# More raw weight slots, earlier, and the final norm's gain spread by TensorE

## The diff under test

- **Slots.** Two slots more stay to the end: `cst`, over masks that are dead once branch A's weights are made (joined at unit 86), and `out_raw`, where the attention's output had its place (joined at 139; that output moves to another dead tile). Eight more are lent early: the split tokens are laid out by halves, hi and lo of tokens 0 to 259 first, and when keys and values of the mixer are done (`used` of the last such unit), the first half is dead and holds eight raw slots from unit 63 on. They leave the ring again at units 71 (four), 97 (two) and 123 (two), when memory rows, the residual and the caches need the place. The units at which the older slots join move by a few, U_LATE from 173 to 170.
- **Waits that this adds.** POOL's loads of memory rows, residual and caches wait for the last split out of the lent slot under them.
- **Final norm.** POOL loads the 2048 gains as one row of 8 KB into partition 0 of `fn_bc`, in chunk 9 ahead of the second half's convolution. PE multiplies a column of ones by it, 512 gains at a time, in plain fp32: `gain_rows`, twice in down 8 (after its second and its sixth unit), twice in down 9. ACT copies each bank to `fn_bc` (`gain_out`).
- **End of ACT's and POOL's programs.** The square root's table is loaded ahead of the first `gain_out`. POOL's copies into `st_out` follow the convolution instead of preceding it. y leaves in three DMAs: prompt rows in two halves (SP, ACT), sample rows (SP).

```diff
 S_NORM, S_ZQ = S_EARLY + 2, S_EARLY + 4
-N_SLOTS = S_ZQ + 1
+S_CST, S_OUT = S_ZQ + 1, S_ZQ + 2
+N_SLOTS = S_OUT + 1
...
+U_OLD = U_AV - 3
+OLD_GONE = {U_AV + 5: range(4), U_AU + 23: (4, 5), U_WQ + 1: (6, 7)}
+U_CST = U_AV + 20
...
+U_MIXED = AT_OUT[3][7] + 21
+U_MORE = [U_MV + 25, U_MV + 30, U_MV + 33, U_MV + 38]
+U_KEYS, U_LATE = U_MV + 28, U_MV + 40
+OLD_SLOTS = list(range(S_MORE, S_MORE + MORE))
...
-        a_hi = at("a_hi", R_X, [P, KD, T], F32R)
-        a_lo = at("a_lo", R_X + XB, [P, KD, T], F32R)
+        a_all = at("a_all", R_X, [P, 2, 2, KD, TH], F32R)
+        a_hi, a_lo = a_all[:, :, 0, :, :], a_all[:, :, 1, :, :]
+        old_raw = at("old_raw", R_X, [P, MORE, UNIT])
...
+                elif n == U_OLD:
+                    sp.wait_ge(used, U_KV[-1][1] + 1)
...
+                elif n == U_CST:
+                    sp.wait_ge(wm_ready, 2)
...
             def memory_in(n):
                 pool.wait_ge(used, AT_AU[n] + 1)
+                pool.wait_ge(lo_ready, OLD_LAST[n] + 1)
...
-            pool.wait_ge(used, AT_AU[5] + 1)
+            pool.wait_ge(lo_ready, max(OLD_LAST[4], OLD_LAST[5]) + 1)
             for rows in ROW_PARTS:
                 pool.dma_start(x_tok[rows, :], ins["x_tok"][rows, :]).then_inc(xt_in, 16)
...
-                if c == NG - 1:
-                    pool.wait_ge(lo_ready, NORM_LAST + 1)
-                    for rows in ROW_PARTS:
-                        pool.dma_start(fn_bc[rows, :], ins["final_norm"].partition_broadcast(rows.stop - rows.start)).then_inc(fn_in, 16)
                 for k in range(2):
+                    if c == NG - 2 and k:
+                        pool.wait_ge(lo_ready, NORM_LAST + 1)
+                        pool.dma_start(fn_bc[0:1, :], ins["final_norm"].unsqueeze(0)).then_inc(fn_in, 16)
...
+            nc.scalar.activation(rsx[:, 2:3], cst[0:NQ, C_EPS:C_EPS + 1], ACT.Sqrt)
+            def gain_out(n):
+                act.wait_ge(ssq, 3 + n)
+                nc.scalar.activation(fn_bc[:, GW * n:GW * n + GW], ps[0:NQ, 4 + n, :], ACT.Copy).then_inc(y_gain, 1)
+            gain_out(0)
+            past(U_DN[NG - 3] + 5)
+            gain_out(1)
             past(U_DN[NG - 2] + 1)
             hidden_high(NG - 1)
-            nc.scalar.activation(rsx[:, 2:3], cst[0:NQ, C_EPS:C_EPS + 1], ACT.Sqrt)
+            gain_out(2)
+            past(U_DN[NG - 2] + 5)
+            gain_out(3)
...
+            def gain_rows(n):
+                if n == 0:
+                    pe.wait_ge(fn_in, 16)
+                if n < 2:
+                    pe.wait_ge(up_out, 2 * NG - 1 + n)
+                else:
+                    pe.wait_ge(ext_ready, 2 * NG - 3 + n)
+                nc.tensor.matmul(ps[0:NQ, 4 + n, :], cst[0:1, C_ONE:C_ONE + NQ], fn_bc[0:1, GW * n:GW * n + GW],
+                                 start=True, stop=True).then_inc(ssq, 1)
...
+                    if c == NG - 3:
+                        later.update({1: lambda: gain_rows(0), 5: lambda: gain_rows(1)})
+                    if c == NG - 2:
+                        later.update({1: lambda: gain_rows(2), 5: lambda: gain_rows(3)})
```

More of the change, by code:

```diff
@@ L148 @@
 KV_SLOTS = [S_LATE, S_LATE + 1]
[L149 to L155, removed]
+U_MIXED = AT_OUT[3][7] + 21
+U_MORE = [U_MV + 25, U_MV + 30, U_MV + 33, U_MV + 38]
+U_KEYS, U_LATE = U_MV + 28, U_MV + 40
+OLD_SLOTS = list(range(S_MORE, S_MORE + MORE))
+JOIN = {U_OLD: OLD_SLOTS, U_TOK: NORM_SLOTS + LENT_SLOTS[:1], U_SQM: LENT_SLOTS[1:], U_GATED: [S_EARLY + 1], U_SCALE: [S_MIXED + 2, S_MIXED + 3], U_EARLY: [S_EARLY],
+        U_VA: [S_ZQ], U_MIXED: [S_MIXED, S_MIXED + 1, S_OUT], U_CST: [S_CST], U_KEYS: [S_LATE, S_LATE + 2], U_LATE: [S_LATE + 1, S_LATE + 3]}
 for _q, _n in enumerate(U_MORE):
     JOIN[_n] = [S_MORE + _q, S_MORE + MORE // 2 + _q]
-SLOT, PREV = [], []
+SLOT, PREV, OLD_LAST = [], [], {}
 _ring = [(_s, -1) for _s in [*range(RAW), *KV_SLOTS]]
@@ L163 @@
         _ring = [_x for _x in _ring if _x[0] not in _gone]
+    if _n in OLD_GONE:
+        for _s in OLD_GONE[_n]:
+            OLD_LAST[_s] = max(_x[1] for _x in _ring if _x[0] == OLD_SLOTS[_s])
+            _ring = [_x for _x in _ring if _x[0] != OLD_SLOTS[_s]]
     if _n == U_FN:
@@ L525, in _ @@
                 elif n == U_MIXED:
+                    for k in range(2):
+                        sp.wait_ge(c_out[k], 32 * H // 2)
                     sp.wait_ge(used, AT_OUT[3][7] + 1)
+                elif n == U_CST:
+                    sp.wait_ge(wm_ready, 2)
                 elif n == U_EARLY:
@@ L542, in _ @@
                 unit(n)
[L543 to L547, removed]
+            for n in range(2):
+                sp.wait_ge(y_done[0], n + 1)
+                sp.wait_ge(y_done[1], n + 1)
+                if n:
+                    sp.dma_start(outs["y"][QS:NQ, :], fn_bc[QS:NQ, :]).then_inc(y_out, 16)
+                else:
+                    sp.dma_start(outs["y"][HALO:NPQ, 0:2 * GW], fn_bc[HALO:NPQ, 0:2 * GW]).then_inc(y_out, 16)
+            sp.wait_ge(y_out, 48)
         @block.gpsimd
@@ L727, in _ @@
                         act.wait_ge(x_in[n], 16)
-                nc.scalar.activation(a_hi[:, k, :], x_raw[:, k, :], ACT.Copy, scale=gain(V_MIX, k)).then_inc(act_hi, 1)
+                nc.scalar.activation(a_hi[:, :, k, :], two(x_raw[:, k, :]), ACT.Copy, scale=gain(V_MIX, k)).then_inc(act_hi, 1)
                 if k in SPLIT_AT:
@@ L982, in _ @@
                 nc.scalar.activation(y, y, ACT.Copy, scale=rsx[:, 2:3]).then_inc(y_done[n % 2], 1)
-            for n in range(2):
-                act.wait_ge(y_done[n], 2)
-            act.dma_start(outs["y"][QS:NQ, :], fn_bc[QS:NQ, :]).then_inc(y_out, 16)
+            act.wait_ge(y_done[0], 2)
+            act.wait_ge(y_done[1], 2)
+            act.dma_start(outs["y"][HALO:NPQ, 2 * GW:D], fn_bc[HALO:NPQ, 2 * GW:D]).then_inc(y_out, 16)
         @block.tensor
@@ L997, in still_block @@
                     for out, s, e in views:
-                        m = nc.tensor.matmul(out, w, a[:, k, s:e], start=first and t == 0, stop=last and t == 2)
+                        m = nc.tensor.matmul(out, w, tokens(a, k, s, e), start=first and t == 0, stop=last and t == 2)
                 return m
@@ L1015, in moving @@
                         for t, (a, w) in enumerate(((hi, w_h), (lo, w_h), (hi, w_l))):
-                            m = nc.tensor.matmul(out, a[:, k, s:e], w, start=first and b == 0 and t == 0,
+                            m = nc.tensor.matmul(out, tokens(a, k, s, e), w, start=first and b == 0 and t == 0,
                                                  stop=last and b == len(ks) - 1 and t == 2)
@@ L1842, in _ @@
             past(U_WQ + 7)
-            for k in range(2):
-                dve.wait_ge(c_out[k], 32 * H // 2)
-            nc.vector.memset(o_hi[:, :, NPQ:QS].bitcast(F32), 0.0)
-            nc.vector.memset(o_lo[:, :, NPQ:QS].bitcast(F32), 0.0)
             past(U_MV + 2)
```

57 lines of the change are left out of this document (38 added, 19 removed).

## The program it belongs to

```
x += W_out [A | B | C | D]( rms_norm(x) @ W_in )    four token mixers, 512 columns each
     A chunked gating, B trailing means, C mLSTM matrix memory, D short gated convolution
x += cross_attention( rms_norm(x), 256 memory rows )
x += ConvFFN( rms_norm(x) )       up to 2 x 5504, causal conv of width 3, silu gate, down to 2048
y  = rms_norm(x) * final_norm     final_norm: 2048 gains
```

## Where the time went without the edit

| | us |
|---|---|
| median of 2 runs | 776.2 (775.78 to 776.61) |
| the profiled execution | 771.82 |
| its span on the slowest core, core 7 | 770.0 |
| spans of the 8 cores | 765.2 to 770.0 |

### One profiled run, no edit

How to read it: one execution, slowest core, us unless ns; L and a number is a source line. 1 busy time by engine, 2 the same in 40 slices (tenths; PEclk the granted TensorE clock), 3 DMA queues, 4 the chain that set the end, 5 groups by cost and what they waited for, 6 DMA issues and landing times.

```text
span 770.0 us, 10399 instructions; the slowest of 8 cores (765.2 to 770.0 us)
## 1 busy us (share of the span) xinstructions
PE 736.2 (96%) x3861; PEld 518.7 (67%) x3861; DVE 633.7 (82%) x655; ACT 526.5 (68%) x646; POOL 272.7 (35%) x243
## 2 busy tenths in 40 slices
PE   3999999999999999999998999999999999999985
PEld 3999778887766866777655666656666666656643
DVE  3879875466598998764898999989999999998876
ACT  4935554344569767663796888878888888777675
POOL 1000000301011010000138859475775959453951
PEclk9999999999999999999999999999999999999998
DMA  8971866787899999999999999999999999999991
GB/s 256 331 229 63 249 188 196 221 253 193 248 266 299 338 337 328 334 332 330 328 339 337 327 337 323 337 330 330 340 331 336 326 338 321 338 334 319 316 328 34
DMA packets 62394, 224.12 MB, mean 291 GB/s; under 512 B 7613, under 2 KB 7691, under 8 KB 61808
## 3 DMA queue, kind: packets, MB, share of 16 engines
q1 hardware_dynamic: 59936, 216.91, 86.8%
q0 software_dynamic: 2256, 6.48, 3.2%
q10 hardware_dynamic: 152, 0.07, 0.1%
HBM read 221.95 MB, written 1.48 MB: 290 GB/s over the span
## 4 chain that ended last, share of the span: by engine, by line
PE 72%; DVE 11%; DMA 10%; ACT 4%; POOL 1%; issue 1%; SPq 0%; ACTq 0%; POOLq 0%
PE ps L1016 43%; PE ps L998 12%; PE ps L1426 9%; DVE w_lo L1470 9%; DMA w_raw<-in_wall 5%; DMA early_b<-in_wall 3%; PE ps L1029 2%; ACT w_hi L704 2%; DMA x_raw<-in_x 1%; PE ps L1040 1%; PE ps L1387 1%; PE ps L1190 1%; PE ps L1106 0%; PE ps L1218 0%; DVE rs_b L1483 0%
## 5 line engine op out<-in xcount | busy, mean ns | idle before, releaser
L1470 DVE TENSOR_TENSOR w_lo<-w_raw,w_hi 128x1024 fp32r<-128x1024 f32 (+1 forms) x154 | 196.6, 1297 | 43.5 <-ACT w_hi L704 41.5
L704 ACT ACTIVATE w_hi<-w_raw 128x1024 fp32r<-128x1024 f32 (+2 forms) x156 | 162.0, 1046 | 85.5 <-PE ps L1016 39.6
L1016 PE MATMUL ps<-w_hi,c_hi 128*74 128x512 f32 (+1 forms) x368 | 145.3, 395 | 5.3 <-DVE w_lo L1470 4.2
L1016 PE MATMUL ps<-w_hi,c_lo 128*74 128x512 f32 (+1 forms) x368 | 143.5, 390 | 0.0
L1016 PE MATMUL ps<-w_lo,c_hi 128*74 128x512 f32 (+1 forms) x368 | 143.3, 389 | 0.0
L1016 PEld LDWEIGHTS ps<-w_hi,c_hi 128*74 128x74 f32 x368 | 52.8, 143 | 43.6 <-DVE w_lo L1470 14.7
L1426 PE MATMUL ps<-w_hi,h_hi 128*74 128x512 f32 x172 | 68.7, 399 | 5.2 <-DVE w_lo L1470 5.1
L1016 PEld LDWEIGHTS ps<-w_lo,c_hi 128*74 128x74 f32 x368 | 52.7, 143 | 30.7 <-issue 0.6
L1016 PEld LDWEIGHTS ps<-w_hi,c_lo 128*74 128x74 f32 x368 | 53.0, 144 | 27.8 <-issue 0.4
L659 POOL COPY st_out<-ext 128x8 f32<-128x8 f32 (+1 forms) x22 | 30.6, 1389 | 111.2 <-ACT ext L941 110.9
L1426 PE MATMUL ps<-w_lo,h_hi 128*74 128x512 f32 x172 | 68.2, 397 | 0.0
(11 more groups left out here) (355 smaller groups left out, 1597.4 us busy)
## 6 DMA issues: line engine op xcount, KB each, us to landing
w_raw<-in_wall SPq DMA_DIRECT2D x150, 512.0 KB, 15.9
more_b<-in_wall SPq DMA_DIRECT2D x36, 512.0 KB, 18.5
more_a<-in_wall SPq DMA_DIRECT2D x35, 512.0 KB, 18.4
norm_raw<-in_wall SPq DMA_DIRECT2D x26, 512.0 KB, 17.9
row_raw<-in_wall SPq DMA_DIRECT2D x25, 512.0 KB, 18.7
mv_t<-in_wall SPq DMA_DIRECT2D x21, 512.0 KB, 15.8
y_raw<-in_wall SPq DMA_DIRECT2D x20, 512.0 KB, 17.9
mk_t<-in_wall SPq DMA_DIRECT2D x18, 512.0 KB, 13.7
```

What stands on the lines that cost most here:

```text
L704: nc.scalar.activation(dst, src, ACT.Copy).then_inc(hi_ready, 1)
L1016: m = nc.tensor.matmul(out, a[:, k, s:e], w, start=first and b == 0 and t == 0, stop=last and b == len(ks) - 1 and t == 2)
L1470: tt(w_lo[:, n % SP, 0:w], raw_of(n), w_hi[:, n % SP, 0:w], ALU.subtract).then_inc(lo_ready, 1)
```

## A guess before measuring

PE waits for the weight stream from 657 us; -12.1 waiting, +3.4 gain rows, -0.7 tail, +0.5 DVE make -8.9 from 771.8, so 762.9, moved by 4.4 to 767.3 us; range 762.5 to 774.

## On the chip

New time over old: 0.9929, so faster.

The changed kernel takes **773.52 us** in the median of 43 executions (764.46 to 814.01), the kernel before 776.47 (42 executions beside it); the ratio is **0.9929** [0.9905, 0.9952]. Executions in which one die lay more than 1% behind the other at a lower clock are not in the ratio. The forecast was 767.3, so the time lies in its range, 6.2 us above its point, and a change of 0.7% is within 2%.

A forecast was written before the change was run, and what follows sets the result against it.

The forecast's parts named there:

- X: How much earlier the weight stream comes by 260 us, kept afterwards; taken as 5.7 us from one slot's issue.
- the bound from the shares: Upper limit on the stream's lead, from its holes between unit 63's issue at 178.46 and 240 us: 6.5 us.
- The sum: PE's path walked from down 5 at its own pace, to 749.5; with the other terms -8.9 us, giving 762.9.
- the first rival: Lead not gained or kept: SP held or slots full in attention, PE still waits for the stream; 771.7, chance 0.17.
- The term of +3.4: Cost of four fp32 gain-row matmuls on PE in downs 8 and 9, 0.86 us each, where PE is the bound.
- The fourth rival: Gain rows hidden: PE waits for landings behind units 387 to 399 and the matmuls fill those waits; 763.9, chance 0.10.
- the third rival: POOL's load of the gains row comes late for down 8, stopping PE; 780.5 at 25 us of flight, chance 0.05.
- The wait of `h_hi` for `hid`: Before unit 401, 2.11 us of waiting for POOL, to shrink by reordering; already counted within the 12.1.
- -0.7: Tail behind PE's end: three stores of y by two engines instead of four; between 0 and -1.1 us.
- the second rival: DVE becomes the bound: its splits, slower beside POOL, pace PE in the last FFN cycles; some +3, 770.3, chance 0.15.
- a constant 4.4: Distance of the profiled execution, 771.8, below the runs' median, 776.2; added to 762.9 to give 767.3.
- the 12.1 us of waiting: PE's waiting behind 657 us, 749.5 against the measured 761.57, put to the stream and single events; expected to vanish.

The follow-up runs named there:

- e8: The changed kernel without the two lasting slots, the eight lent ones kept: ratio 0.9967 to the kernel before, 767.2 us on full-clock cores.
- e10: The changed kernel with each of PE's four gain rows multiplied out twice: ratio 0.9985 to the kernel before, 765.0 us on full-clock cores, 775.2 on pair cores.
- e6: The changed kernel with gains broadcast by SP's load behind the last weight unit, no gain rows on PE: ratio 0.9904 to the kernel before, 761.6 us on full-clock cores.
- e5: The changed kernel itself, without an edit, rerun as a measure: ratio 0.9917 to the kernel before, 761.8 us on full-clock cores, 771.8 on pair cores.
- batches 2 and 3: Two groups of follow-up runs, on chips where the kernel before takes 773.92 and 773.28 us.
- e1: The kernel before's slots and token layout, with the change's gain rows and new program end: ratio 0.9962 to the kernel before, 775.9 us on full-clock cores.
- e11: The changed kernel with SP's gains broadcast, no gain rows on PE, only POOL's first convolution tap: ratio 0.9917 to the kernel before, 760.8 us on full-clock cores.
- e7: The changed kernel with only the first convolution tap computed on POOL: ratio 0.9926 to the kernel before, 760.8 us on full-clock cores, 771.2 on pair cores.

## Afterwards

### Why the prediction was right and where it was wrong

**The bound, the lead and its use: right.** The stream was what PE waited for, the holes before 240 were closed, the lead was kept to the end, and ACT's waits for landings went from 7.0 to 26.6 us to 0 to 2.8. X was put at 5.7 with 6.5 as its bound, and came out at 6.3 to 6.8 by the bytes of the two windows: the bound from the shares was the better end. PE ended at 752.6 on core 0, where 752.9 to 753.5 stood, but that nearness is luck in part. The sum begins with down 5 at 600.52 and needs 152.4 to 153.0 from there. Core 0 began it at 595.74 and needed 156.8. Core 7, the core of the sum, needed 154.0 with PE alone on its chain:

```profile
595.95 5.53 PE ps L1486 x24
...
738.78 11.19 PE ps L1486 x48
750.00 0.70 DVE x_tok L1836
```

So PE's path was put 1.0 to 1.6 short, and the earlier start made it up. That start is no term of the sum, and it need not come from the change: in the profile before, too, the cores begin down 5 between 595.3 and 600.7.

**How the lead is kept: right in the outcome, thin in the reason.** "X stays as it is" was argued from a full stream; the ring's fullest place was left to the first rival, and the two slots more stood there as half a sentence, without a price. e8 has only these two less and loses 5.4: they are what held the lead, and the first rival lay that close.

**The rows of gains.** The term of +3.4 was of the right size: 0.86 each behind one another (e10: 3.44 expected by its trace, 3.3 measured). In place a row takes 1.00, the turn being the part left out. But the term counts in one direction only: adding four more costs all of it, taking the four out gives 0.2 (e6), since POOL's convolutions and the stream stand right behind PE. The fourth rival asked whether waits for landings hide the rows. With the rows in place there is next to no such wait (0 to 2.8 us of ACT's); with the rows out, landings are on the chain of four cores of eight and POOL on that of the others. That the end without rows would lie 3.4 lower, as the sum has it, is what did not come.

**The row's load: right.** Issued at 705.9 on core 0, it landed 5.9 us later, nearly the 6.2 of the earlier trace rows; the third rival is dead. The Trainium skill (SBUF — State Buffer, "SBUF: two separate sides") warns of such a load beside a DVE operation in a two-port mode. DVE's operations here are splits with two inputs, and the load came in time; how much of its 5.9 us was such a wait, no run shows. What the same section says of DVE and GpSimd, an exclusive lock for a whole instruction, the trace shows elsewhere, and more than that: POOL's copy of 8 columns took, on core 0 (ns, min/median/max),

```profile
L689 POOL COPY ext<-f_st x22: 187/1190/6782, 393.7 to 727.5; 128x8 f32<-128x8 f32 x20, 128x6 f32<-128x6 f32 x2
```

and the longest of them ended when DVE first stood still, for 0.25 us:

```profile
660.15 6.78 POOL L689 COPY ext<-f_st 128x8 f32<-128x8 f32 x1 [7.21 <-ACT ext L972]
...
667.12 1.64 DVE L1534 TENSOR_TENSOR w_lo<-vc,w_hi 128x1024 fp32r<-128x1024 f32 x1 [0.25 <-ACT w_hi L735]
```

It lay through six of DVE's splits and not through one, so here the trace goes beyond the page.

**POOL's order.** The wait of `h_hi` for `hid` was to shrink from 2.11; it is 3.3 on core 0. There it isn't on the chain, but it is the first thing to come up when PE gets faster.

**The tail: missed by 0.7 to 1.0.** -0.7 was forecast, +0.3 came on the cores compared (core 0: 752.56 to 761.3 is 8.7; before, core 7: 761.57 to 770.0, 8.4). Over all cores it is 8.6 to 9.0 now and was 8.4 to 9.1, so nothing was won. The stores go out sooner, as said:

```profile
752.16 0.40 PE L1486 MATMUL ps<-w_lo,h_hi 128*74 128x512 f32 x1
...
756.54 0.62 SPq L572 DMA_DIRECT2D out_y<-fn_bc  x1
757.16 0.62 ACTq L1027 DMA_DIRECT2D out_y<-fn_bc  x1
757.26 0.46 SPq L570 DMA_DIRECT2D out_y<-fn_bc  x1
```

The last issue ends 5.2 us behind PE instead of 6.25 (767.82 in the earlier trace rows), but the program ends 3.6 us behind it instead of 2.2. That goes with twice the bytes per store; no run took them apart.

**DVE: the second rival is half true.** Its price shows on single cores: sixteen splits on the path of core 0, thirteen in 16.71 us on core 5 of e5's profile, which ended at 765.0. There POOL's convolution stands ahead of them on the chain. Against the 154.0 of core 7, the 156.8 of core 0 puts the price of POOL's and DVE's stretches together at 2.8, near the rival's 3; four of the six full-clock cores of that profile do not pay it. The slowest of eight cores stands 2.8 above the median one (764.5 and 761.7), and an execution is as long as its slowest core.

**The step that failed is the last one:** the sum was made on the slowest core of one execution, whose clock was full, and then moved by a constant 4.4, the distance of that execution to the median. The 4.4 is no constant. On the chips of batches 2 and 3 an execution of the kernel before without pair cores takes 773.9 and 772.4 in the median, the eight with them 775.4 to 779.1; of the changed kernel 767.0 and 766.7 without, 773.6 to 775.2 with. So a low stretch cost 2 to 4 us before and costs 7 to 8 now. The cause that I read in the chains: before, PE waited for the stream behind 657 (12.1 us on the profiled core), and a delayed PE finds its weights landed; the change removed just that waiting. e1's four cores at 0.958 among the others, and e10 and e11, where the pair's time moves with PE's work, speak for it; e1's cores 6 and 7 show that a stretch before 260 us is hardly taken up. A low stretch in the kernel before is in no profile, so this cause is argued and not shown. Where the clock is full the forecast comes nearer and is still low: 762.9 for an execution by the sum, 766.5 in the median (764.5 to 769.0). A full-clock core gains 7.7 and 7.0, not 8.9: besides the tail, the 12.1 us of waiting were read from one core, while ACT's waits for landings, 23.6 there, were 7.0 to 26.6 over the eight. On a pair core 2 us of the change are left. The median is a mixture of the two, and the point, 767.3, came close to one of its parts for the wrong reason. That 773.5 lies in the range is luck in part: its upper end, 774, was set for a lead that is not gained, and the lead was gained.

Still open: why two neighbours get the lower clock in some executions, and whether the change makes it more frequent. In batches 2 and 3, 7 of 19 executions of the changed kernel had cores at a lower clock and 11 of 51 of the kernel before, too few to say.

### What to carry to other kernels

When waits are removed from an engine, first ask which disturbances they were absorbing: a delay that came free under a wait for weights costs its full length once the engine is the bound to the end, and then the median is set by the disturbed executions. Price a removal on every core and not only on the slowest one, and look for the bound right behind: here PE, POOL's last convolutions and the stream stood within 2.5 us of each other, so that an added matmul cost all its time while a removed one gave nothing. Compare a forecast path with the same core and from the same start; here a start 5 us earlier hid a path that was too short. A prefetch lead has two sizes, how early it is won and how many buffers hold it through the slowest consumer's stage; test both.

### What the runs showed of the hardware

Two neighbouring cores can get a granted clock of 0.81 for some 160 us, in the midst of steady work (370 to 531 us in the profiles of the changed kernel, e7, e10 and e11, 91 to 250 in that of e1), while another core of the same die, as busy, keeps 1.00; 72 matmuls then take 18.91 us instead of 16.66. A copy of 8 columns on POOL took between 0.19 and 6.78 us, the longest through six of DVE's splits, until DVE paused. The same program took 773.3 to 782.7 us in the median on three chips.
